# Hybrid decoder trunk: low parts of the weight chunks split during attention are made by GpSimd

**Profile.** One profiled execution on the slowest core, in us unless ns is written; L12 is line 12 of the kernel. 1 busy time (PEld: TensorE's weight loads), 2 busy tenths in 40 slices (PEclk: granted clock), 3 DMA queues, 4 the chain that ended last, 5 costly groups with the idle time before them and its releaser, 6 DMA issues.

```text
span 550.9 us, 8602 instructions
## 1 busy us (share of the span) xinstructions
PE 539.7 (98%) x3167; PEld 402.3 (73%) x3167; DVE 392.8 (71%) x650; ACT 294.6 (53%) x595; POOL 46.8 (8%) x88
## 2 busy tenths in 40 slices
PE   8999999999999999999999999999999999999995
PEld 7777868778767766668887787777876776776774
DVE  3696996689985778656738499668977687587542
ACT  5756734626765555543633873572475454456532
POOL 4101101120000000000520110013000000000000
PEclk9999999999999999999999999999999999999999
DMA  9876484455120111002333845627422111100013
GB/s 267 209 208 173 95 196 92 98 124 143 42 69 8 38 39 40 25 16 77 91 96 88 220 119 153 125 59 154 98 72 79 39 39 43 34 2 1 1 38 114
DMA packets 92056, 49.91 MB, mean 91 GB/s; under 512 B 40928, under 2 KB 90224, under 8 KB 92016
## 3 DMA queue, kind: packets, MB, share of 16 engines
q1 hardware_dynamic: 88864, 44.91, 32.2%
q0 software_dynamic: 1536, 3.15, 2.4%
q10 hardware_dynamic: 1616, 1.32, 0.8%
HBM read 44.12 MB, written 2.10 MB: 84 GB/s over the span
## 4 chain that ended last, share of the span: by engine, by line
PE 76%; DVE 11%; issue 4%; SPq 4%; DMA 2%; ACT 2%; POOL 0%; POOLq 0%; DVEq 0%; ACTq 0%
PE z_ps L1549 11%; PE z_ps L1551 11%; PE z_ps L1550 11%; PE t_ps L1649 7%; PE s_ps L1625 7%; PE o_ps L1685 5%; PE a_ps L1685 4%; PE o_ps L1549 3%; PE o_ps L1551 3%; PE o_ps L1550 3%; DVE w_lo L1151 2%; DVE probs L1322 2%; PE t_ps L1654 1%; PE t_ps L1659 1%; DMA swp<-E 1%
## 5 line engine op out<-in xcount | busy, mean ns | idle before, releaser
L1079 ACT ACTIVATE probs<-s_ps,mn 128x128 f32<-128x128 f32 (+3 forms) x128 | 66.7, 526 | 71.9 <-DVE mn L1438 70.5
L1549 PE MATMUL z_ps<-h_hi,w_hi 128*128 128x512 f32 x248 | 101.3, 409 | 0.0
L1551 PE MATMUL z_ps<-h_hi,w_lo 128*128 128x512 f32 x248 | 97.1, 391 | 0.0
L1550 PE MATMUL z_ps<-h_lo,w_hi 128*128 128x512 f32 x248 | 96.8, 390 | 0.0
L902 ACT ACTIVATE w_hi<-stage 128x1024 fp32r<-128x1024 f32 x54 | 57.2, 1060 | 60.8 <-PE z_ps L1551 35.8
L1438 DVE TENSOR_REDUCE mn<-s_ps 128x1 f32<-128x384 f32 (+3 forms) x88 | 52.3, 636 | 28.0 <-PE s_ps L1633 27.8
L1151 DVE TENSOR_TENSOR w_lo<-stage,w_hi 128x1024 fp32r<-128x1024 f32 x54 | 65.9, 1221 | 5.4 <-ACT w_hi L902 4.6
L1549 PEld LDWEIGHTS z_ps<-h_hi,w_hi 128*128 128x128 f32 x248 | 46.8, 189 | 13.5 <-issue 3.9
L1551 PEld LDWEIGHTS z_ps<-h_hi,w_lo 128*128 128x128 f32 x248 | 46.5, 188 | 10.2
L1550 PEld LDWEIGHTS z_ps<-h_lo,w_hi 128*128 128x128 f32 x248 | 46.8, 189 | 8.6 <-issue 0.2
L1447 DVE COPY probsT<-t_ps 128x512 f32<-128x512 f32 (+1 forms) x48 | 32.9, 685 | 22.1 <-PE t_ps L1649 21.8
(11 more groups left out here) (246 smaller groups left out, 924.9 us busy)
## 6 DMA issues: line engine op xcount, KB each, us to landing
stage<-in_w_in SPq DMA_DIRECT2D x27, 512.0 KB, 4.2
stage<-in_w_in SPq DMA_DIRECT2D x34, 256.0 KB, 4.0
stage<-in_cmp_k_w SPq DMA_DIRECT2D x8, 512.0 KB, 4.0
stage<-in_cmp_v_w SPq DMA_DIRECT2D x8, 512.0 KB, 4.4
stage<-in_w_out SPq DMA_DIRECT2D x8, 512.0 KB, 3.4
stage<-in_w_out SPq DMA_DIRECT2D x16, 256.0 KB, 3.9
swp<-E POOLq DMA_DIRECT2D x48, 64.0 KB, 2.3
out<-xT SPq DMA_DIRECT2D x7, 256.0 KB, 2.4
```

The lines of the kernel that those rows point to most:

```text
L1079: act.activation(probs[:, 4 * pair + 2 * g + r, c0:c0 + W], s_ps[g][:, at * W:(at + 1) * W], ACT.Exp, scale=-1.0, bias=mn[:, m % 2, g, at: ...
L1549: pe.matmul(bank, w_hi[:, slot, at:at + P], x_hi, start=first, stop=False)
L1550: pe.matmul(bank, w_hi[:, slot, at:at + P], x_lo, start=False, stop=False)
L1551: ins = pe.matmul(bank, w_lo[:, slot, at:at + P], x_hi, start=False, stop=last)
```

**Starting point.**

- median of 3 runs: 552.68 us (552.44 to 552.89)
- profiled execution: 552.69 us, span 550.9 us, granted clock 0.998
- PE busy: 539.7 us (98%)
- DVE busy: 392.8 us (71%)
- ACT busy: 294.6 us (53%)
- POOL busy: 46.8 us (8%)
- w_lo on DVE, line 1151, 128x1024: 54 times, mean 1221 ns

**Computes.**

```python
def hybrid_layer(x, ...):
    h = rmsnorm(x, g)
    z = h @ w_in                      # (512, 1024) @ (1024, 2840)
    ...                               # z is cut into u_lru, g_lru, q, g_nsa, kc, vc, ks, vs, kwn, vwn, gate_logits
    y_lru = rg_lru(causal_depthwise_conv(u_lru, conv_w, conv_b), wa, ba, wi, bi, lam)
    o_cmp, p_cmp = cmp_attention(q, ...)
    o_slc = slc_attention(...)
    o_win = win_attention(...)
    y_nsa = gates[0] * o_cmp + gates[1] * o_slc + gates[2] * o_win
    y = concatenate([y_lru * silu(g_lru), y_nsa * silu(g_nsa)])
    return x + y @ w_out
```

**Modification.** The plan marks each split from the fourth chunk on. Those whose LO stands after CS2 of a layer and before the next ON, NORM or ZP are given to GpSimd: eight in the first layer and nine in the last, the OT chunks among them. For these GpSimd waits for the high part and makes the whole 128 x 1024 low part, and raises a semaphore of its own, low_pool; VectorE leaves them out. Whoever waits for a low part waits for the counter of the engine that makes it.

```diff
--- before.py
+++ after.py
@@ -393,6 +393,17 @@
         self.loads += self.split[n:]
         self.split_no = {key: n for n, key in enumerate(self.split)}
         self.load_no = {key: n for n, key in enumerate(self.loads)}
+        inside, low, counts, n = False, {}, {"pool": 0, "dve": 0}, N_RING
+        for st in sched:
+            inside = st[0] in ("CS2", "LO", "HI") and inside or st[0] == "CS2" or inside and st[0] not in ("ON", "NORM", "ZP")
+            if st[0] in ("ON", "LO") and n < len(self.split):
+                low[n] = "pool" if inside else "dve"
+                n += 1
+        self.low = {}
+        for n in range(len(self.split)):
+            who = low.get(n, "dve")
+            counts[who] += 1
+            self.low[n] = (who, counts[who])
         self.z_no = {key: n for n, (key, *_) in enumerate(self.z)}
         self.aux_no = {key: n for n, (key, *_) in enumerate(self.aux)}
         self.e_no = {key: n for n, key in enumerate(self.e)}
@@ -538,6 +549,7 @@
         stored = sem("stored")
 
         first_w, first_hi, lo_pool = sem("first_w"), sem("first_hi"), sem("lo_pool")
+        low_pool = sem("low_pool")
         hi_split, lo_dve, cmp_used = sem("hi_split"), sem("lo_dve"), sem("cmp_used")
 
         z_full, z_dve = sem("z_full"), sem("z_dve")
@@ -628,7 +640,8 @@
 
         def wait_low(eng, n):
 
-            eng.wait_ge(lo_dve, n + 1)
+            who, count = plan.low[n]
+            eng.wait_ge(low_pool if who == "pool" else lo_dve, count)
             if n < 2:
                 eng.wait_ge(lo_pool, n + 1)
 
@@ -864,8 +877,15 @@
                 pool.wait_ge(hi_split, n + 1)
                 pool.tensor_tensor(lo[:, HALF:], stage_of(plan.split[n])[:, HALF:], hi[:, HALF:].bitcast(F32), ALU.subtract).then_inc(lo_pool, 1)
             root(-1)
+            split = N_RING
             for st in sched:
                 kind = st[0]
+                if kind in ("ON", "LO") and split < len(plan.split):
+                    if plan.low[split][0] == "pool":
+                        hi, lo = split_into(split)
+                        pool.wait_ge(hi_split, hi_count(split))
+                        pool.tensor_tensor(lo, stage_of(plan.split[split]), hi.bitcast(F32), ALU.subtract).then_inc(low_pool, 1)
+                    split += 1
                 if kind == "ON":
                     for m in (2 * st[2], 2 * st[2] + 1):
                         add_square(st[1], m)
@@ -1291,7 +1311,8 @@
                 if kind == "EV":
                     projected(("Z", *st[1:]))
                 if kind in ("ON", "LO") and split < len(plan.split):
-                    split_lo(split)
+                    if plan.low[split][0] == "dve":
+                        split_lo(split)
                     split += 1
                 if kind == "ON" and st[1] + 1 < DEPTH:
                     h_low(st[1], 2 * st[2] + 1)
```

**Effect.** About level: a run takes 0.30% more time than it did.

The kernel with the change took 554.23 us (median of 7 runs, 553.62 to 555.10), the kernel before 552.68 us in the same 7 rounds (552.20 to 553.27). The ratio is 1.0030 with a 95% interval of 1.0019 to 1.0041: slower by 1.55 us. The forecast was 552.4 us, at most 553.2.

The account below looks back on a forecast made before the run. TensorE was taken to set the pace in both layers' attention, with VectorE's spared work nearly all beside the path. 552.7 - 0.3 us of TensorE waits, nothing added for GpSimd, gave 552.4 us, within 551.3 to 553.2.

Parts of the forecast that it names:

- TensorE sets the pace in attention, and no low part is waited for: In both layers' attention TensorE is busy 19.05 of 20 us; its waits are for probabilities, none for a low part.
- VectorE is spared 20 us: In both layers' attention 17 subtractions of 1.18 us leave VectorE, about 20 us in all, nearly all beside the path.
- A gain of about 0.3 us: Of TensorE's attention waits, at most 1.3 us, the part a low part in VectorE's queue pushed back: about 0.3 us.
- A whole chunk takes GpSimd 3.3 us, and the last two are ready in time: GpSimd needs about 3.3 us per chunk; last two low parts ready about 504.9 and 508.2, the last first used 509.61.
- I see no slowing of one by the other: VectorE's add at 263.09 took 0.68 us while GpSimd worked, so no slowing between the two engines was added.
- The window looked at: TensorE's waits as read in the first and last attention: 0.4 and 0.9 us, all for probabilities.
- The slower side: Each of 17 GpSimd operations delays a row-minima reduction 0.3 us and TensorE waits: 5.1 us added, 557.8 us; chance 0.10.

**Why the prediction failed.**

The main cause of the 1.55 us: at the beginning of each attention one GpSimd subtraction of 2.4 us keeps VectorE from a short multiplication with both inputs in SBUF until it ends. The multiplication then lasts 1.86 us in place of 0.17 in the first layer, and 2.13 in place of 0.21 in the last. What TensorE needs next comes through VectorE's queue, so TensorE waits 1.14 us more in the first layer and 0.79 us more in the last. In the last layer that is the hold of 1.92 us less the 1.14 us that VectorE was spared just there; in the first the spared low part stood behind what TensorE needed. With only those two subtractions returned to VectorE the kernel took 552.01 us; with only those two on GpSimd it took 554.08 us; with each subtraction cut in four it took 552.35 us (before: 552.35 us in the same session, and 552.68 us beside the kernel with the change, 554.23 us).

- **TensorE sets the pace in attention, and no low part is waited for: right but for the beginning of attention.** No low part made by GpSimd shows among TensorE's waits. But where the last attention begins, TensorE waited 0.5 us for VectorE already before the change.
- **VectorE is spared 20 us: wrong in effect.** The 17 subtractions left it, but four groups of its other operations grew by 12.0 us, and its busy time fell by 6.5 us.
- **A gain of about 0.3 us: not seen.** The waits it was to come from, deep inside the two attentions, stayed at 0.4 and 0.9 us. The wait that a low part in VectorE's queue did push back was another, the 0.5 us at the beginning of the last attention: VectorE made a low part from 411.67 us, and right behind it, at 412.81, the copy that TensorE was waiting for. No run here shows that wait gone, as each kernel either kept this low part on VectorE or held VectorE by GpSimd. With the two harmful subtractions back on VectorE the ratio to the kernel before was 0.9995, with an interval from 0.9986 to 1.0004, which doesn't rule out some tenths.
- **A whole chunk takes GpSimd 3.3 us, and the last two are ready in time: right in outcome, the size too high.** It took 2.36 to 2.63 us, and the last low part was ready at 507.69 us and needed at 510.91. The 3.3 us had doubled a GpSimd addition of 1.65 us, made between the layers before the change (GpSimd's own half-width subtractions at the start of that kernel took 1.29 and 1.51 us). The addition began 0.05 us after a VectorE operation with two inputs in SBUF; its like takes 1.14 us where such an operation is about over. That spread of 1.14 to 1.65 us was the warning that one of the two engines waits for the other, and it was read as the price of a busy neighbour. The Trainium skill, "GPSIMD Engine Reference", section "Elementwise — side-by-side cycle accounting", has a two-input addition of 2048 elements at 1.96 times VectorE's time; here it is 2375 / 1220 ns = 1.95 for 1024.
- **"I see no slowing of one by the other", and so nothing added to the sum: the step that failed.** In its place 1.14 + 0.79 = 1.93 us of new waits of TensorE stand in the trace after, and the median rose by 1.55 us. The step rested on one VectorE addition that kept its 0.68 us inside a GpSimd operation. That addition reads one input from PSUM. In the trace after, operations with both inputs in SBUF that come up inside a GpSimd subtraction are held, and those with an input in PSUM keep their length: inside the subtraction of 159.30 to 161.68 us, an operation on 512 elements with an input from PSUM took 0.68 us, and the next one, with both in SBUF, 1.46 us in place of 0.69. The Trainium skill, "SBUF — State Buffer", section "Who interferes with whom", states this rule: a VectorE instruction with two SBUF inputs contends with a GpSimd instruction that reads SBUF, the second blocks until the first has ended, and with at most one SBUF input, outside the two-port modes, there is no contention. The traces agree: beside the 0.68 and 1.46 us, the held multiplication of the first attention ended at 148.27 us, right behind GpSimd's subtraction at 148.23.
- **The window looked at: too narrow.** TensorE's waits were read in 185:255 and 435:530. Attention begins near 140 and 405 us. There VectorE has a chain of short dependent operations ahead of row minima or of the copy of turned probabilities, and the 0.5 us that TensorE waited in the last layer said that VectorE was critical there.
- **The slower side was named, its size was not right.** The forecast's way to a slower time, with a chance of 0.10, was a delay of 0.3 us in each of 17 places, 5.1 us in all. The mechanism, two engines hindering each other, was the true one; but VectorE was held for 12.0 us in all, and only two of the holds reached TensorE, for 1.93 us.

**What to carry to other kernels.**

Work given to GpSimd is only in part taken off VectorE when both read SBUF (here 12.0 of about 20 us came back): price it by what VectorE has queued at that moment, and look for its operations with two SBUF inputs just ahead of something TensorE waits for. To show that two engines don't hinder each other, choose operations of the kind that will overlap, not the nearest one. If the work must go to GpSimd, cut it into short instructions (2.4 us into four here took the loss away), or leave the few at critical places on VectorE. Neither made this kernel faster than it had been (ratios 1.0001 and 0.9995, both intervals around 1): TensorE was busy for 98% of the span before already.

**What the runs showed of the hardware.**

- The hold ends with the GpSimd instruction and not with its queue of work. In the kernel with each subtraction cut in four, beside four back-to-back pieces of 256 columns, small VectorE operations of the last attention were held by 0.25 and 0.46 us and got in between; beside one whole subtraction, by 1.92 us.
- A one-input copy on GpSimd also holds VectorE's two-input operations, until the end of the copy (an end at 146.62 us behind GpSimd's at 146.60, in the kernel that copies in place of subtracting). It makes 1024 columns in 1.04 us, where the two-input subtraction takes 2.38 us.
- It works both ways: two subtractions of GpSimd that began 0.03 us after VectorE's 0.43 us copy of the coefficients took 2.63 and 2.62 us, against 2.36 at least. The second of them, where the copy had begun at 446.41 us:

```profile
446.44 2.62 POOL L887 TENSOR_TENSOR w_lo<-stage,w_hi 128x1024 fp32r<-128x1024 f32 x1 [11.16 <-ACT w_hi L922]
```

- That copy has a single input, in SBUF, and it was held as well. Beside GpSimd's pieces the spread of the coefficients, 128x512, took 0.91 us in place of 0.43:

```profile
146.25 0.91 DVE L1484 COPY probsT<-coef 128x512 f32<-128x512 f32 x1
```

The Trainium skill, "SBUF — State Buffer", section "Who interferes with whom", counts copies in a two-port mode among the operations that contend; the 0.43 us for 512 elements, against 0.68 us for a copy of 512 from PSUM, fits a faster mode, but no run here shows which mode it ran in. Not every operation with one SBUF input is held: the reciprocal of 8 elements at 463.34 us in the trace after, inside a GpSimd subtraction, took 0.19 us, as elsewhere (0.19 to 0.20).
